# Sums over a head's channels in the feature projection: one fp32 product, or two one-pass products of a split operand

**Profiler page.** The page is one execution under the profiler, slowest core; times in us unless marked ns, Lnnn a source line. Parts: engine busy times, 40 slices in busy tenths (PEclk is TensorE's granted clock), DMA queues, the critical chain, the costliest instruction groups (busy, mean ns, idle before and its releaser), DMA issues. The chain is left out here.

```text
span 2662.7 us, 65008 instructions
## 1 busy us (share of the span) xinstructions
PE 2548.7 (96%) x27889; PEld 2178.4 (82%) x27889; DVE 1512.0 (57%) x2310; ACT 1306.0 (49%) x2252; POOL 378.2 (14%) x360
## 2 busy tenths in 40 slices
PE   6999999999999999989999999999999999999997
PEld 5998998877767776779988998888888888888786
DVE  4566665443045655544444444563324889898886
ACT  4655562322134434434444444562221788877775
POOL 0112122331000000001212221200000122222221
PEclk9999999999999999999999999999998999999999
DMA  4234253222123224112221201154354899999994
GB/s 115 81 116 147 100 178 126 77 100 80 42 92 101 72 78 157 60 49 77 58 63 52 69 22 35 50 142 125 100 213 174 320 387 397 393 388 384 379 382 140
DMA packets 156695, 407.45 MB, mean 153 GB/s; under 512 B 18351, under 2 KB 98929, under 8 KB 144137
## 3 DMA queue, kind: packets, MB, share of 16 engines
q1 hardware_dynamic: 142729, 365.66, 38.7%
q0 software_dynamic: 9216, 25.19, 3.3%
q10 hardware_dynamic: 4480, 12.72, 1.2%
HBM read 331.60 MB, written 80.28 MB: 155 GB/s over the span
## 5 line engine op out<-in xcount | busy, mean ns | idle before, releaser
L2705 DVE TENSOR_TENSOR ex_wL<-wx,ex_wH 128x2048 fp32r<-128x2048 f32 x192 | 435.3, 2287 | 51.2 <-ACT ex_wH L2613 50.0
L2613 ACT CAST ex_wH<-wx 128x2048 fp32r<-128x2048 f32 x192 | 363.9, 1908 | 121.1 <-PE ex_bank L2495 67.8
L2493 PE MATMUL ex_bank<-ex_wH,ex_xTH 128*128 128x512 f32 x512 | 202.4, 395 | 0.6 <-DVE ex_xTL L2710 0.6
L2495 PE MATMUL ex_bank<-ex_wL,ex_xTH 128*128 128x512 f32 x512 | 199.9, 390 | 0.0
L2494 PE MATMUL ex_bank<-ex_wH,ex_xTL 128*128 128x512 f32 x512 | 199.3, 389 | 0.0
L721 PE MATMUL ph_acc<-ph_wH,uH 128*128 128x512 f32 (+1 forms) x416 | 167.3, 402 | 0.0
L413 PE MATMUL pf_acc<-uH,pf_wH 128*128 128x348 f32 x648 | 160.9, 357 | 6.3 <-DVE pf_wL L535 6.3
L721 PE MATMUL ph_acc<-ph_wH,uL 128*128 128x512 f32 (+1 forms) x416 | 164.4, 395 | 0.0
L721 PE MATMUL ph_acc<-ph_wL,uH 128*128 128x512 f32 (+1 forms) x416 | 163.8, 394 | 0.0
L1633 POOL TENSOR_TENSOR rw_Q<-rw_M,maskn 116x104 f32<-116x104 f32 x80 | 32.4, 406 | 814.8 <-DVE rw_M L1675 814.8
L413 PE MATMUL pf_acc<-uL,pf_wH 128*128 128x348 f32 x648 | 138.9, 323 | 0.0
(11 more groups left out here) (423 smaller groups left out, 6869.4 us busy)
## 6 DMA issues: line engine op xcount, KB each, us to landing
wx<-in_expert_w_gate SPq DMA_DIRECT2D x32, 2048.0 KB
wx<-in_expert_w_up SPq DMA_DIRECT2D x32, 2048.0 KB
wx<-in_expert_w_down SPq DMA_DIRECT2D x32, 2048.0 KB
fw<-in_w_in SPq DMA_DIRECT2D x27, 512.0 KB, 21.4
hw<-in_w_in SPq DMA_DIRECT2D x40, 256.0 KB
mb_gt<-s_pT SPq DMA_DIRECT2D x16, 512.0 KB, 3.5
gw<-in_w_in SPq DMA_DIRECT2D x15, 512.0 KB, 4.4
s_pT<-at_gev SPq DMA_DIRECT2D x30, 256.0 KB, 2.1
```

Of the source, the lines that this page charges most:

```text
L2493: nc.tensor.matmul(out, aH, bH, start=first, stop=False)
L2495: return nc.tensor.matmul(out, aH, bL, start=False, stop=last)
L2613: nc.scalar.copy(wH[:, w, part], raw(j, s)[:, part]).then_inc(w_high, 1)
L2705: nc.vector.tensor_tensor(wL[:, w, part], raw(j, s)[:, part], wH[:, w, part], ALU.subtract).then_inc(w_low, 1)
```

**Starting point.**

- median of 3 runs: 2672.13 us (2667.92 to 2673.27)
- the profiled execution: 2664.44 us, span 2662.7 us
- PE busy: 2548.7 us (96%)
- VectorE (DVE) busy: 1512.0 us (57%)
- ScalarE (ACT) busy: 1306.0 us (49%)
- POOL busy: 378.2 us (14%)

**Task.**

```python
r, k, v = p[..., :c0], p[..., c0:c1], p[..., c1:c2]
a = jax.nn.sigmoid((a0 + xa @ a2).astype(f32))
g = jax.nn.sigmoid(xg) @ g2
kk = heads(k * k_k)
kk = kk / jnp.maximum(jnp.sqrt(jnp.sum(kk * kk, axis=-1, keepdims=True)), 1e-12)   # sum 1 ("ss")
k = k.astype(f32) * (1.0 + (a - 1.0) * k_a.astype(f32))
...
bonus = (jnp.sum(r * k * r_k.astype(f32), axis=-1, keepdims=True) * v)             # sum 2 ("bs")
```

**Modification.** Each of the two operands of the sums (`kn`, the squares; `rk`, the bonus terms) is split: ScalarE copies it rounded to fp32r into a high part, POOL subtracts that from it into a low part, and PE makes two one-pass products with a matrix of ones in fp32r, summed in PSUM, in the place of one fp32 product. POOL has two more instructions for a pair, ahead of and behind `kh`; ScalarE has two more, the copy of the squares right behind them and that of the bonus terms behind the gate. Three of the four new tiles lie where the weights of the next stage (`hw`) are loaded ahead. That load is cut in two: the first five slices wait for the last sum of squares, the last three for the last bonus sum, and with the second part the stores of the last pair stand behind that wait in SyncE's order.

```diff
--- before.py
+++ after.py
@@ -38,6 +38,7 @@
 
 
 LATE = 164000
+HW = 86688
 
 
 class Shared:
@@ -238,6 +239,10 @@
         g2 = sb("pf_g2", [128, 2, 128])
         ones = sb("pf_ones", [128, 128])
         ones_row = sb("pf_ones_row", [128, TC])
+        onesR = sb("pf_onesR", [128, 128], F32R)
+        rkH = sb("pf_rkH", [128, T], F32R)
+        knH, knL, rkL = (nc.alloc_sbuf_tensor_at("pf_" + name, [128, T], F32R, offset=HW + at)
+                         for name, at in (("knH", 0), ("knL", 4 * T), ("rkL", 16384 - 4 * T)))
         acc = ps("pf_acc", [128, 2, 3, 512])
         wide = ps("pf_wide", [128, 2, 512])
         w_ready = [sem(f"pf_w_ready{s}") for s in range(2)]
@@ -249,6 +254,7 @@
         head_in = sem("pf_head_in")
         consts, par_turned, par_read, made = sem("pf_consts"), sem("pf_par_turned"), sem("pf_par_read"), sem("pf_made")
         lora = sem("pf_lora")
+        kn_high, kn_low, rk_high, rk_low = (sem("pf_" + k) for k in ("kn_high", "kn_low", "rk_high", "rk_low"))
         wa_in, g2_in = [sem(f"pf_wa_in{z}") for z in range(2)], [sem(f"pf_g2_in{z}") for z in range(2)]
         KINDS = ("wa", "g", "ss", "bs")
         wide_done = {k: sem(f"pf_{k}_done") for k in KINDS}
@@ -285,9 +291,17 @@
         def _(pool):
             tt = nc.gpsimd.tensor_tensor
             for p in range(NF):
+                pool.wait_ge(kn_high, p + 1 + OPEN)
+                if p > 0:
+                    pool.wait_ge(wide_done["ss"], 3 * p + OPEN)
+                tt(knL[:], kn[:], knH[:].bitcast(F32), ALU.subtract).then_inc(kn_low, 1)
                 pool.wait_ge(prep_act, ac(p, "Pi"))
                 pool.wait_ge(prep_dve, dv(p, "kp"))
                 tt(kh[:], kp[:], Pi[:], ALU.mult).then_inc(prep_pool, 1)
+                pool.wait_ge(rk_high, p + 1 + OPEN)
+                if p > 0:
+                    pool.wait_ge(wide_done["bs"], 3 * p + OPEN)
+                tt(rkL[:], rk[:], rkH[:].bitcast(F32), ALU.subtract).then_inc(rk_low, 1)
                 pool.wait_ge(prep_dve, dv(p, "kk"))
                 pool.wait_ge(wide_read["wa"], 6 * p + 6 + OPEN)
                 if p > 0:
@@ -338,7 +352,8 @@
             for n in range(2, NTILE + 1):
                 load(n)
                 if n == NTILE:
-                    sp.dma_start(c.hw[:], w_v[:, :, DIFF_COL:DIFF_COL + 512]).then_inc(head_in, 16)
+                    sp.wait_ge(wide_done["ss"], 3 * NF + OPEN)
+                    sp.dma_start(c.hw[:, 0:5], w_v[:, 0:5, DIFF_COL:DIFF_COL + 512]).then_inc(head_in, 16)
                 for k, js in ((4, (KHAT,)), (5, (KAP, RHAT)), (6, (VAL, GATED, BHAT, BONUS))):
                     p, j = pair_of(n - k)
                     if p >= 0 and j == 0:
@@ -347,12 +362,14 @@
                 p, j = pair_of(n - 6)
                 if p >= 0 and j == 0 and p + 2 < NF:
                     load_lora(p + 2)
+            sp.wait_ge(wide_done["bs"], 3 * NF + OPEN)
+            sp.dma_start(c.hw[:, 5:], w_v[:, 5:, DIFF_COL:DIFF_COL + 512]).then_inc(head_in, 16)
             for x in (KHAT, KAP, RHAT, VAL, GATED, BONUS, BHAT):
                 store(NF - 1, x)
             sp.wait_ge(evicted, LASTG + 1 + OPEN)
             sp.dma_start(c.pT[RT + GT - 1, :, META:], xs[:, LASTG % 2, 1 + META:1 + T]).then_inc(gate_out, 16)
             sp.wait_ge(gate_out, 16 + OPEN)
-            sp.wait_ge(head_in, 16 + OPEN)
+            sp.wait_ge(head_in, 32 + OPEN)
             for j in range(7):
                 sp.wait_ge(stored[j], 16 * NF + OPEN)
 
@@ -362,14 +379,16 @@
                 lo_, hi = PIECES[j]
                 if kind == "ss":
                     if j == 0:
-                        pe.wait_ge(prep_act, ac(p, "kk2"))
+                        pe.wait_ge(kn_low, p + 1 + OPEN)
+                        pe.wait_ge(made, 7 + OPEN)
                     if j == 2:
                         pe.wait_ge(wide_read["ss"], 3 * p + 1 + OPEN)
                     elif p == 0:
                         pe.wait_ge(wide_read["wa"], 6 + OPEN)
                     else:
                         pe.wait_ge(wide_read["bs"], 3 * (p - 1) + 2 + j + OPEN)
-                    last = mm(wide[:, (j + 1) % 2, 0:hi - lo_], ones[:], kn[:, lo_:hi], start=True, stop=True)
+                    mm(wide[:, (j + 1) % 2, 0:hi - lo_], onesR[:], knH[:, lo_:hi], start=True, stop=False)
+                    last = mm(wide[:, (j + 1) % 2, 0:hi - lo_], onesR[:], knL[:, lo_:hi], start=False, stop=True)
                 elif kind == "g":
                     if j == 0:
                         pe.wait_ge(g2_in[p % 2], 16 * (p // 2) + 16 + OPEN)
@@ -390,11 +409,12 @@
                         last = mm(wide[:, h, 0:hi - lo_], wa[half(h), p % 2, :], lo[half(h), 0, lo_:hi], start=True, stop=True)
                 else:
                     if j == 0:
-                        pe.wait_ge(prep_dve, dv(p, "rk"))
+                        pe.wait_ge(rk_low, p + 1 + OPEN)
                         pe.wait_ge(wide_read["wa"], 6 * p + 12 + OPEN) if p + 1 < NF else pe.wait_ge(wide_read["g"], 3 * p + 3 + OPEN)
                     if j == 2:
                         pe.wait_ge(wide_read["bs"], 3 * p + 1 + OPEN)
-                    last = mm(wide[:, j % 2, 0:hi - lo_], ones[:], rk[:, lo_:hi], start=True, stop=True)
+                    mm(wide[:, j % 2, 0:hi - lo_], onesR[:], rkH[:, lo_:hi], start=True, stop=False)
+                    last = mm(wide[:, j % 2, 0:hi - lo_], onesR[:], rkL[:, lo_:hi], start=False, stop=True)
                 last.then_inc(wide_done[kind], 1)
 
             FILL = ({2: ("wa", 0, 0), 4: ("wa", 0, 1), 6: ("wa", 0, 2)},
@@ -484,6 +504,8 @@
             def squares(p):
                 act.wait_ge(mixed, 3 * p + 3 + OPEN)
                 nc.scalar.activation(kn[:], mk[:], ACT.Square, scale=q(K_K, p)).then_inc(prep_act, 1)
+                act.wait_ge(prep_act, ac(p, "kk2"))
+                nc.scalar.copy(knH[:], kn[:]).then_inc(kn_high, 1)
 
             def gate(p):
                 for j, (lo_, hi) in enumerate(PIECES):
@@ -491,6 +513,11 @@
                     if j == 0 and p > 0:
                         act.wait_ge(stored[GATED], 16 * p + OPEN)
                     nc.scalar.copy(g[:, lo_:hi], wide[:, j % 2, 0:hi - lo_]).then_inc(wide_read["g"], 1)
+
+            def reads(p):
+                act.wait_ge(prep_dve, dv(p, "rk"))
+                act.wait_ge(wide_done["bs"], 3 * p + OPEN)
+                nc.scalar.copy(rkH[:], rk[:]).then_inc(rk_high, 1)
 
             def roots(p, pieces):
                 for j in pieces:
@@ -521,6 +548,7 @@
                 elif j == 1:
                     roots(p, (2,))
                     gate(p)
+                    reads(p)
                 elif p + 1 < NF:
                     decay_and_rate(p + 1)
             evict(LASTG)
@@ -604,6 +632,8 @@
             for h in range(2):
                 nc.vector.memset(ones[half(h), half(h)], 1.0).then_inc(made, 1)
                 nc.vector.memset(xs[:, h, 0:1], 0.0).then_inc(made, 1)
+            dve.wait_ge(made, 6 + OPEN)
+            nc.vector.tensor_copy(onesR[:], ones[:]).then_inc(made, 1)
             split_low(0)
             split_low(1)
             dve.wait_ge(par_turned, 1 + OPEN)
```

**Outcome.** The kernel now needs 0.63% more time.

| | us |
|---|---|
| before, median of 5 runs | 2672.13 (2667.92 to 2673.27) |
| changed, median of 5 runs | 2686.61 (2686.0 to 2690.88) |
| ratio | 1.0063, 95% interval 1.0052 to 1.0075 |
| the changed kernel's profiled execution | 2686.57, span 2684.4 |

What follows compares the result with a forecast made beforehand. It took PE, busy almost without a gap in the feature projection, as the bound: 12.5 us saved, about 18 added by waits for the low part of the squares, 5 at the end, so about 11 more: 2683 us, range 2673 to 2694.

Steps and rivals of the forecast that it cites:

- The product's price: Feature projection, PE's stream: fp32 product 0.58 us, two one-pass products about 0.32; 0.26 saved for each of 48, 12.5 us.
- POOL's subtraction is too late: Sums of squares: copy and subtraction make the low part late, so PE waits 2.3 us in each of 8 pairs.
- the forecast's 219.9: Likeliest time in us when the low part of the squares is ready, within 219.1 to 220.1; PE wants it at 217.6.
- its 18: Feature projection: PE's waits for the low part of the squares over 8 pairs, about 18 us in all, not given back.
- The last pair: End of the feature projection: bonus parts have slack except here, where PE waits for them 1 to 2 us.
- The tail: Stage end: seven last-pair stores issued late behind 0.8 MB of weights; 5 us more, the last pair's waits included.
- The way to a faster kernel: Feature projection: POOL subtraction of about 1.1 us, PE hardly waits, tail hidden: 2661 us; faster given 0.13.

**Why the prediction was right.**

It forecast a slower kernel, 2683 us between 2673 and 2694, about 11 us more; measured were 2686.6 us, 14.5 more. The main cause of the measured outcome is two losses of about 8 us each inside the feature projection. TensorE's (PE's) stretch of products became 8.3 us longer, since 13.0 us of saved products met 20.3 us of new waits, the largest being 12.2 us for POOL's subtraction that makes the low part of the squares. And the tail of the stage, from the last tile product to the next stage's first product, became 8.1 us longer, since the stores were issued late. With the low part of the squares not waited for (and left out of the sum) the kernel stood at 1.0019 of the kernel before and not 1.0063; with no store held up behind the weights' waits at 1.0040; with both at 0.9992; and the kernel before with the late transfers alone, without a split, at 1.0037.

- **The product's price: right.** It put the fp32 product at 0.58 us of the stream and two one-pass products at 0.32, so 12.5 us saved. They took 0.31, so 13.0 us.
- **POOL's subtraction is too late: right, with one part in the wrong place.** It said that the low part of the squares would be ready 2.3 us after PE wanted it, in each of 8 pairs. The chain came out as forecast: POOL's subtraction ended 14.55 us after the last low-rank product of the tile before had started (221.09 - 206.54), where the forecast's 219.9 was 14.5 us behind it (205.39 in the kernel before). PE, though, came 0.8 us later than forecast: the three bonus sums ahead were shorter by 0.8 us as predicted, but the third one needs a PSUM half that VectorE has first to read, and in the kernel before that sum already started 0.26 us late, at 214.86. So PE waited 0.81 us there and 1.54 us for POOL, 2.35 together. The step that the prediction missed is that a saving ahead of a wait on VectorE is not kept: of the 17.8 us that answer to its 18, 5.6 were that wait and 12.2 POOL's.
- **The last pair: one of two waits was seen.** The wait for the low part of the bonus terms was 1.1 us, forecast 1 to 2. Not forecast were 2.1 us for a gate copy. The prediction saw that the last pair's stores stand behind SyncE's wait for the last bonus sum; it overlooked that the other wait, for the last sum of squares, holds four stores of the pair before, and that the gate copy needs one of those buffers. With the late transfers put into the kernel before, a wait of 2.2 us for the gate copy appeared by itself.
- **The tail: right in kind, less than half of its size.** It gave 5 us, the last pair's waits included; the tail took 8.1 us more and the last pair's two waits 3.2, so 11.3. Of the 8.1, the next stage's first transfer came 11.4 us behind PE's last tile product where it had been 5.0, 6.4 us more. The rest is what PE's clock added: PE stood still for 8.8 us, its granted clock was 0.50 after that, and the eight fp32 products that open the next stage took 3.75 us and not 2.02, 1.7 us more. With no store held up the tail was 10.6 us, not 15.9. The forecast had 12.5 us saved, 18 and 5 lost; what came was 13.0, 17.8 and 11.3. So this term is where its total fell short.
- **The way to a faster kernel: its condition is near what a run made.** It said that the kernel would take 2661 us if the subtraction took 1.1 us and the tail were hidden. With the subtraction on VectorE it took 1.23 us, PE's waits for it fell to 3.2 us and PE's stretch was 381.2 us, equal to the 380.8 of before, not 10 us under it: the bonus wait on VectorE (5.5 us), the gate copy (2.2), the low part of the bonus terms (1.4) and what is left for the squares eat the rest of the saving. With the tail hidden too, the gate copy's wait would go with it, so an estimate from these numbers is about 2 us under the kernel before, 2670 and not 2661. The two together were not run.

Why POOL took 3.03 us and not 2.42: it started at 218.06 while VectorE was in a product of two SBUF operands (217.59 to 218.82), and 218.82 plus 2.4 is 221.2, close to its end at 221.09. In the first pair, where it began at 87.37, behind VectorE's product (86.04 to 87.28), it took 2.41. The other side of it is in the last pair, where VectorE's 1.24 us product and the next one take over 3.4 us each, each as long as POOL's instruction beside it lasts and then its own time. VectorE's and POOL's timelines of the changed kernel:

```profile
416.00 3.42 DVE L617 TENSOR_TENSOR pf_Pp<-pf_kk,pf_Pp 128x1040 f32<-128x1040 f32 x1
419.35 3.48 DVE L573 TENSOR_TENSOR pf_v<-pf_xs,pf_xo 128x1040 f32<-128x1040 f32 x1
```

```profile
415.92 2.40 POOL L304 TENSOR_TENSOR pf_rkL<-pf_mr,pf_rkH 128x1040 fp32r<-128x1040 f32 x1 [16.04 <-ACT pf_rkH L520]
418.28 3.44 POOL L309 TENSOR_TENSOR pf_b<-pf_kk,pf_a 128x1040 f32<-128x1040 f32 x1
```

POOL begins at 415.92, VectorE at 416.00; VectorE ends at 419.42, which is POOL's end (418.32) and 1.1 us; POOL's next instruction, begun at 418.28, ends at 421.72, which is VectorE's end and 2.3 us. The Trainium skill, in the section "SBUF: two separate sides" of "SBUF — State Buffer", states that VectorE and GpSimd (POOL) share a port pair by "an exclusive lock", held for the whole instruction by whichever starts first, where VectorE's instruction has two inputs in SBUF and POOL's reads SBUF. This trace agrees, with these times. And of POOL's duration itself the Trainium skill's "GPSIMD Engine Reference", section "Elementwise — side-by-side cycle accounting", gives an fp32 `tensor_tensor` add of 2048 elements as taking 1.96 times as long as on VectorE; here 2.42 us undisturbed over 1.23 is 1.97.

What stays open: the stages behind, whose code is untouched, took between 2226.5 and 2241.5 us in the profiled executions, and no run here explains that. The spread is as large as what the change costs, so it may be why a stage that was 5.3 us shorter with the low part not waited for and no store held up gave a kernel whose ratio, 0.9992, can't be told from 1.

**What to carry to other kernels.**

When a product on a saturated in-order engine is made cheaper by splitting its operand, price the split as latency, not as work: find the time at which the engine asks for the operand, add the copy and the subtraction to the operand's finish, and count the difference for every use. The slack of the other waits in the same stretch must be read too, because a saving ahead of a wait without slack (here 0.8 us for a pair) is lost. And a transfer that is moved behind a new wait takes everything behind it in that queue along: look for the buffers that those later stores set free, and for the barrier at which they must have landed.

**What the runs showed of the hardware.**

- After 8.8 us without work at a barrier PE restarted at a granted clock of 0.50, and so it did after 3.5 us in the run with no store held up. After 3.7 us, with both edits, it restarted at 1.00, and the granted clock fell to 0.50 from 424 us on, 1.3 us later; after 2.33 us in the kernel before it stayed at 1.00. In the changed kernel this cost 2.3 us over the idle time: the eight fp32 products at the restart took 3.75 us and not 2.02, and the three products behind them 1.43 us to the fourth and not 0.79.
- VectorE and POOL shut each other out for whole instructions, in both directions, where each has two operands in SBUF: a VectorE product of 1.24 us took 3.42 us since POOL had begun 0.08 us earlier, and POOL's next one took 3.44 us and not 2.42.
- A sum over channels with 348 columns took 0.58 us of PE's stream as an fp32 product and 0.31 us as two one-pass products, so each of the two costs about what the tile products at its side do (0.16 us).
